# Two entry low-rank products in one loop, and the next head's products issued at a head's end

## What was changed

Both entry products run in one loop over the input tiles: for each tile the three banks of "lo" and three further banks (5 to 7) of "glo". Their low weight parts are made by GpSimd instead of VectorE, and ScalarE rounds their weights after the norm's root and not before it. The weights of head 0 are loaded and split without waiting for "glo". The decay product takes all 128 rows of its operands, the added ones zero, instead of 16; the sample token's values are taken from the rounded parts, in two rows, and no longer in fp32 from one column. Within a head's end, the next head's decay product, sample values and value tiles 0, 1 and 2 are issued between the sample token's outer product, its output and the norm; at the last head's end the first 15 products of the first pair's keys stand there. ScalarE and VectorE get the next head's steps in matching places.

```diff
+    jobs = [("norm", FULL), ("lo", FULL)]
+    jobs += [(("g decay", 0), FULL)]
     for h in range(GH):
-        jobs += [(("g decay", h), FULL), (("g K", h), FULL), (("g Q", h), ONE)] + \
-                [(("g gate", h, vt), ONE) for vt in range(VT)] + [(("g norm", h), ONE)]
+        jobs += [(("g K", h), FULL), (("g Q", h), ONE)] + [(("g gate", h, vt), ONE) for vt in range(VT)]
+        if h + 1 < GH:
+            jobs += [(("g decay", h + 1), FULL)]
+        jobs += [(("g norm", h), ONE)]
     for i in range(NP):
         jobs += [((job, i), FULL) for job in ("K", "W", "A", "N", "V")]
...
+        X_PARTS = rounded("x_parts", xh_at, 2 * KT, XC)
+        XH, XL = X_PARTS[:, 0:KT, :], X_PARTS[:, KT:2 * KT, :]
         WKH, WKL = rounded("wk_high", ws_at, D), rounded("wk_low", ws_at + 1024, D)
...
+            for n, (low, weight, high) in enumerate(((WKL, N_WLO, WKH), (WGL, N_WGLO, WGH))):
+                pool.wait_ge(w_hi, n + 1)
+                nc.gpsimd.tensor_tensor(low[:, 0:D], weight, high[:, 0:D].bitcast(F32), ALU.subtract).then_inc(entry_low, 1)
+            pool.wait_ge(entry_low, 2)
+            nc.gpsimd.memset(GA2, 0.0).then_inc(g_clear, 1)
...
             for h in range(GH):
+                if h == GH - 1:
+                    pair_low(0, "V")
                 pool.wait_ge(g_sp, h * (NG + 1) + 1)
                 if h:
                     pool.wait_ge(g_stored, 32 * h)
                 pool.dma_start(GS0, gla_s[h, :, :]).then_inc(gs_loaded, 16)
-                if h == GH - 1:
-                    pair_low(0)
...
-            pe.wait_ge(w_lo_ready, SPLIT["lo"])
-            for b in FULL:
-                for kt in range(KT):
-                    if b == 0:
-                        pe.wait_ge(x_lo, kt + 1)
+            pe.wait_ge(entry_low, 1)
+            for kt in range(KT):
+                pe.wait_ge(x_lo, kt + 1)
+                for b in FULL:
                     wide("lo", b, kt, WKH, WKL)
-            pe.wait_ge(w_lo_ready, SPLIT["glo"])
-            for b in FULL:
-                for kt in range(KT):
-                    wide("glo", b, kt, WVH, WVL)
+                if kt == 0:
+                    pe.wait_ge(entry_low, 2)
+                k = slice(kt * P, kt * P + P)
+                for b, (c0, n) in enumerate(XB):
+                    last = split_mm(bank[5 + b][:, 0:n], WGH[:, k], WGL[:, k], XH[:, kt, c0:c0 + n],
+                                    XL[:, kt, c0:c0 + n], kt == 0, kt == KT - 1)
+                    if kt == KT - 1:
+                        last.then_inc(glo_done, 1)
             pe.wait_ge(con_loaded, 16)
             pe.wait_ge(own_ready, 1)
...
-            for h in range(GH):
+            def decay(h):
+                if h == 0:
+                    pe.wait_ge(glo_ready, 3)
                 pe.wait_ge(gw_loaded["A2"], h * 16 + 16)
                 for b, (c0, n) in enumerate(TB):
                     pe.wait_ge(out_of[b], JOB[b, ("g decay", h)] - 1)
-                    mm(bank[b][:, 0:n], GA2[0:16, :], GLO[0:16, c0:c0 + n], True, True).then_inc(done[b], 1)
-
+                    mm(bank[b][:, 0:n], GA2, GLO[:, c0:c0 + n], True, True).then_inc(done[b], 1)
...
+            def sample_values(h):
+                pe.wait_ge(w_lo_ready, LOW["g V", h])
                 if h:
                     pe.wait_ge(g_v, h * (NG + 1))
+                    pe.wait_ge(g_sp, h * (NG + 1))
                 for kt in range(KT):
-                    last = mm(bank[3][0:1, 0:DV], XO[:, kt, RC - 2:RC - 1],
-                              WB[:, G_V + kt * DV:G_V + (kt + 1) * DV], kt == 0, kt == KT - 1)
+                    v = slice(kt * DV, kt * DV + DV)
+                    both = X_PARTS.rearrange("p (s k) x -> p s k x", s=2)[:, :, kt, T]
+                    mm(bank[3][0:2, 0:DV], both, WVH[:, v], kt == 0, False)
+                    last = mm(bank[3][0:2, 0:DV], both, WVL[:, v], False, kt == KT - 1)
                 last.then_inc(g_vps, 1)
-                pe.wait_ge(w_lo_ready, SPLIT["g V", h])
...
+            def values(h, tt):
+                if tt >= 1:
+                    pe.wait_ge(g_v, h * (NG + 1) + tt)
+                t = slice(tt * P, tt * P + P)
+                for kt in range(KT):
+                    v = slice(kt * DV, kt * DV + DV)
+                    out = bank[4 - tt % 2][:, 0:DV]
+                    mm(out, XH[:, kt, t], WVH[:, v], kt == 0, False)
+                    mm(out, XL[:, kt, t], WVH[:, v], False, False)
+                    last = mm(out, XH[:, kt, t], WVL[:, v], False, kt == KT - 1)
+                last.then_inc(g_vps, 1)
+
...
+            def meanwhile(h, n):
+
+                if h + 1 < GH:
+                    if n == 0:
+                        decay(h + 1)
+                        sample_values(h + 1)
+                    values(h + 1, n)
+                else:
+                    for m in range(5 * n, 5 * n + 5):
+                        projection(0, m)
...
+            def gla_head(h):
+                if h == 0:
+                    sample_values(0)
+                for tt in range(3 if h else 0, NG):
+                    values(h, tt)
+                    if h == 0 and tt == 1:
+                        decay(0)
+                pe.wait_ge(w_lo_ready, LOW["g K", h])
                 for b in FULL:
                     for kt in range(KT):
...
-                mm(bank[6][0:1, DV:DV + P], GK_[:, T:TS], IDF, True, True).then_inc(g_kst, 1)
+                mm(bank[6][0:2, DV:DV + P], GK_[:, T:TS].to_broadcast([P, 2]), IDF, True, True).then_inc(g_kst, 1)
                 pe.wait_ge(g_ksm, h + 1)
-                mm(bank[5][:, 0:DV], GKS[0:1, :], VSM[0:1, :], True, True).then_inc(g_out, 1)
+                mm(bank[5][:, 0:DV], GKS[0:2, :], VSM[0:2, :], True, True).then_inc(g_out, 1)
+                meanwhile(h, 0)
                 pe.wait_ge(g_s1, h + 1)
                 for vt in range(VT):
                     last = mm(bank[6][:, vt:vt + 1], GS0[:, vt * P:(vt + 1) * P], GQ_[:, OWN:NO], True, True)
                 last.then_inc(g_os, 1)
+                meanwhile(h, 1)
                 pe.wait_ge(g_sq, h + 1)
                 pe.wait_ge(out_of[2], JOB[2, ("g norm", h)] - 1)
                 for vt in range(VT):
                     last = mm(bank[2][:, 0:NO], ONES, GSQ[:, vt, :], vt == 0, vt == VT - 1)
                 last.then_inc(done[2], 1)
-
...
+                meanwhile(h, 2)
+
+            for h in range(GH):
+                gla_head(h)
...
-            weight_high("lo", WKH, N_WLO, D, lo_w_loaded, 32, None, 0)
-            weight_high("glo", WVH, N_WGLO, D, lo_w_loaded, 32, None, 0)
...
+            weight_high("lo", WKH, N_WLO, D, lo_w_loaded, 32, None, 0)
+            weight_high("glo", WGH, N_WGLO, D, lo_w_loaded, 32, None, 0)
...
+            gla_high_values(0)
...
+                act.wait_ge(glo_done, b + 1)
+                nc.scalar.copy(GLO[:, c0:c0 + n], bank[5 + b][:, 0:n]).then_inc(glo_ready, 1)
...
+                nc.scalar.copy(VSM[0:2, :], bank[3][0:2, 0:DV]).then_inc(g_v, 1)
...
+                if h + 1 < GH:
+                    gla_high_values(h + 1)
+                else:
+                    pair_high(0, "V")
...
                 else:
                     pair_high(0, "K")
-                    pair_high(0, "V")
...
+                act.wait_ge(g_kst, h + 1)
+                nc.scalar.copy(GKS[0:2, :], bank[6][0:2, DV:DV + P]).then_inc(g_ksm, 1)
...
+                if h + 1 < GH:
+                    decay_exponents(h + 1)
+                    sample_values_out(h + 1)
+                    values_out(h + 1, 0)
...
+                if h + 1 < GH:
+                    values_out(h + 1, 1)
...
+                if h + 1 < GH:
+                    decays(h + 1)
+                    for tt in (2, 3):
+                        values_out(h + 1, tt)
...
-            weight_low("lo", WKL, N_WLO, WKH, D)
-            weight_low("glo", WVL, N_WGLO, WVH, D)
...
+            gla_low_values(0)
...
+                if h + 1 < GH:
+                    log_decays(h + 1)
                 dve.wait_ge(gs_loaded, h * 16 + 16)
                 dve.wait_ge(g_out, h + 1)
                 V_.scalar_tensor_tensor(GS0, GS0, GAS, bank[5][:, 0:DV], ALU.mult, ALU.add).then_inc(g_s1, 1)
                 if h + 1 < GH:
-                    gla_low(h + 1)
...
+                    gla_low_keys(h + 1)
+                    decay_sums(h + 1)
+                else:
+                    dve.wait_ge(w_hi, SPLIT["K", 0])
+                    V_.tensor_tensor(WKL[:, 0:D], WB[:, W_K:W_V], WKH[:, 0:D].bitcast(F32), ALU.subtract
+                                     ).then_inc(pair_lo, 1)
+                gla_merge(h)
```

More of the change, by code:

```diff
@@ L109 @@
 SPLITS = ["lo", "glo"] + [(w, h) for h in range(GH) for w in ("g V", "g K")] + \
-         [(w, i) for i in range(NP) for w in "KV"]
+         [("V", 0), ("K", 0)] + [(w, i) for i in range(1, NP) for w in "KV"]
 SPLIT = {key: n + 1 for n, key in enumerate(SPLITS)}
+LOW = {key: n + 1 for n, key in enumerate(SPLITS[2:])}
```

(119 more changed lines are left out.)

41 lines of the change are left out of this document (17 added, 24 removed).

## The program it belongs to

```python
SEQ, D_MODEL = 1024, 1024          # and one sample token per core
GLA_HEADS, GLA_DK, GLA_DV, GLA_GATE_RANK = 4, 128, 256, 16

proj = xn @ lp['w_in']
shifted = token_shift(proj[..., :N_SHIFT], prev @ lp['w_in'][:, :N_SHIFT], lp['mu'])
r, k, v, w_lo, a_lo = split_cols(shifted, SHIFT_SIZES)                 # w_lo, a_lo: 64 columns each
gq, gk, gv, g_lo, gate_a, gate_b = split_cols(proj[..., N_SHIFT:], REST_SIZES)
...
log_a = jax.nn.log_sigmoid((g_lo @ lp['gla_a2'] + lp['gla_ab'])) / GLA_GATE_NORMALIZER
# GLA, per head: S_t = diag(exp(log_a_t)) S_(t-1) + k_t^T v_t ;  o_t = q_t S_t
o_g = o_g * lax.rsqrt(jnp.mean(o_g * o_g, axis=-1, keepdims=True) + GLA_NORM_EPS) * lp['gla_g']
```

## Where the time went without the edit

| | |
|---|---|
| Time before, median of 3 runs | 1169.69 us (1154.16 to 1189.13) |
| The profiled execution's own time | 1157.58 us |
| Its span on the slowest core (core 3) | 1155.8 us |
| Spans of the 8 cores | 1136.8 to 1155.8 us |
| TensorE busy (matmul) | 1040.9 us, 90% of the span |
| VectorE, ScalarE, GpSimd busy | 472.4, 322.0, 142.7 us |
| Chain of work that ended last | TensorE 76%, VectorE 10%, ScalarE 4%, DMA 3% |
| ScalarE, timeline: cast of the first entry weight | starts at 24.76 us, after 3.57 us idle behind the DMA of the weight of "glo" |

### Profiler output for the unedited kernel

The page is one execution under the profiler, slowest core; times in us unless marked ns, Lnnn a source line. Parts: engine busy times, 40 slices in busy tenths (PEclk is TensorE's granted clock), DMA queues, the critical chain, the costliest instruction groups (busy, mean ns, idle before and its releaser), DMA issues.

```text
span 1155.8 us, 27238 instructions; the slowest of 8 cores (1136.8 to 1155.8 us)
## 1 busy us (share of the span) xinstructions
PE 1040.9 (90%) x12400; PEld 906.0 (78%) x12400; DVE 472.4 (41%) x1044; ACT 322.0 (28%) x552; POOL 142.7 (12%) x84
## 2 busy tenths in 40 slices
PE   5599998989889999899998998999899958689997
PEld 3479696969779869868777787788698658589997
DVE  0730606051425456455544545465654553310001
ACT  4341414141235043143233331441331420110010
POOL 0000000000104121132032031121211310000000
PEclk9599898989878989889989899899889877599999
DMA  8040302120102112013022031111111046179742
GB/s 247 5 160 1 109 16 69 55 88 19 48 14 72 39 58 41 23 58 62 8 68 47 3 82 38 59 26 39 58 35 30 3 101 235 48 220 338 280 151 70
DMA packets 73620, 90.23 MB, mean 78 GB/s; under 512 B 54160, under 2 KB 56416, under 8 KB 71328
## 3 DMA queue, kind: packets, MB, share of 16 engines
q1 hardware_dynamic: 72416, 85.84, 24.4%
q0 software_dynamic: 1088, 2.64, 0.7%
HBM read 80.06 MB, written 8.40 MB: 77 GB/s over the span
## 4 chain that ended last, share of the span: by engine, by line
PE 76%; DVE 10%; issue 5%; ACT 4%; DMA 3%; SPq 1%; DVEq 0%; ACTq 0%
PE bank L569 74%; ACT phase L1025 2%; DMA gram_relay<-phase 1%; DMA phase<-gram_relay 1%; DVE phase L1450 1%; DVE x_low L1327 1%; ACT L1021 1%; DVE phase L1445 1%; DVE phase L1330 1%; PE bank L832 1%; DMA phase<-in_w_glo 1%; ACT wv_high L1032 1%; DVE phase L1461 1%; DVE phase L1342 1%; SPq L401 1%
## 5 line engine op out<-in xcount | busy, mean ns | idle before, releaser
L569 PEld LDWEIGHTS bank<-phase 64*64 64x64 f32 (+3 forms) x4504 | 184.1, 145 | 96.8 <-issue 43.8
L569 PE MATMUL bank<-phase 64*64 64x64 f32 (+3 forms) x4504 | 231.9, 240 | 30.7 <-DVE phase L1461 14.1
L569 PE MATMUL bank<-phase,kept 64*64 64x64 f32 (+2 forms) x2368 | 215.5, 267 | 13.5 <-ACT phase L1025 10.5
L569 PEld LDWEIGHTS bank<-phase,kept 64*64 64x64 f32 (+1 forms) x2368 | 183.8, 169 | 29.4 <-issue 7.5
L569 PE MATMUL bank<-kept 128*128 128x129 f32 (+5 forms) x816 | 159.2, 339 | 18.3 <-ACT phase L1025 8.6
L569 PEld LDWEIGHTS bank<-kept 128*128 128x128 f32 (+3 forms) x816 | 110.4, 196 | 50.4 <-issue 18.8
L569 PE MATMUL bank<-x_high,wk_high 128*128 128x342 f32 x312 | 110.2, 353 | 19.9 <-DVE x_low L1327 17.2
L569 PE MATMUL bank<-kept,phase 64*64 64x64 f32 (+2 forms) x2072 | 96.6, 236 | 22.0 <-issue 21.5
L1025 ACT ACTIVATE phase<-bank,kept 128x342 f32<-128x342 f32 (+2 forms) x120 | 61.9, 535 | 189.6 <-PE bank L569 188.1
L569 PEld LDWEIGHTS bank<-kept,phase 64*64 64x64 f32 (+2 forms) x2072 | 88.9, 150 | 26.1 <-issue 24.4
L569 PE MATMUL bank<-x_low,wk_high 128*128 128x342 f32 x312 | 103.5, 332 | 0.0
(11 more groups left out here) (150 smaller groups left out, 1231.0 us busy)
## 6 DMA issues: line engine op xcount, KB each, us to landing
kept<-in_w_gu SPq DMA_DIRECT2D x44, 512.0 KB, 16.7
kept<-in_w_pair SPq DMA_DIRECT2D x32, 512.0 KB, 4.8
kept<-in_w_d SPq DMA_DIRECT2D x8, 1408.0 KB, 9.1
kept<-in_w_gla SPq DMA_DIRECT2D x8, 1024.0 KB, 5.1
phase<-in_xT SPq DMA_DIRECT2D x8, 513.0 KB, 9.5
kept<-in_w_gla SPq DMA_DIRECT2D x8, 512.0 KB, 5.5
gram_relay<-phase SPq DMA_DIRECT2D x16, 256.0 KB, 3.9
kept<-in_w_o SPq DMA_DIRECT2D x8, 512.0 KB, 9.0
```

The lines of the kernel that those rows point to most:

```text
L569: return nc.tensor.matmul(out, lhsT, rhs, start=start, stop=stop)
```

## Forecast, written ahead of the run

TensorE, busy for 90% of the span and working in program order, was taken as the bound. Entry 15, heads' ends 22 and last head 7 summed to 44 us, from 1157.6 to 1114; predicted 1115 us, range 1098 to 1140.

## Measured

The kernel now needs 5.4% less time.

The changed kernel took 1123.24 us (median of 4 runs, 1102.76 to 1129.95) against 1168.40 us of the kernel before (median of 4 runs). The ratio is 0.9458, with a 95% interval of 0.9291 to 0.9624: 5.4% faster. The profiled execution took 1102.76 us against 1157.58, and the slowest core is core 3 again, with a span of 1101.0 us.

What follows compares the result with a forecast made beforehand.

Steps and rivals of the forecast that it cites:

- The entry: Entry products before head 0: done at about 56 us instead of 71, no waiting for tiles; 15 us counted.
- The start was forecast 2 us earlier: Start of the entry products: 2 us earlier, since the norm no longer waits behind a weight's DMA.
- where 56 was forecast: End of the entry products: after 4 us at 1.2 GHz and 21 us at 2.4 GHz, about 56 us.
- The value tiles' waits for ScalarE: Head 0 after the entry: ScalarE's evacuations cost 2 to 3 us of waits.
- The heads' ends: Last output product to next head's first value tile: 7 us instead of 14.6, 7.5 us at each of three ends.
- if the clock stays up: Heads' ends: condition under which decay products and sample values need 1.9 us each, other small products 1.6 us.
- the waits that remain: Heads' ends: about 1.5 us of TensorE waits left within the 7 us.
- The last head: Last GLA head: 6 us from moving GpSimd's two weight subtractions apart, 1 us from the filled end; 7 us.
- The 1 us counted for filling the last end: End of the last head: 1 us gained from the filled end.
- The forecast of the other side: Value tiles: TensorE stalls behind ScalarE's decay steps, 1.2 GHz costs 23 us per head, 1180 us; slower by over 2%: 0.02.
- the 1114 of the sum: Whole kernel: 44 us off the profiled execution's 1157.6 us, with RWKV pairs and feed-forward layer unchanged.

## Looking back

### Why the prediction was right, and where it was mis-sized

The forecast was 1115 us in a range of 1098 to 1140, and a faster kernel with a chance of 0.93. The kernel took 1123.24 us as a median, 0.9458 of the kernel before. That the median lies so near 1115 is partly luck: the forecast was counted from the profiled execution of 1157.58 us, and its counterpart is 1102.76 us, a gain of 54.8 us where 44 were forecast, near the low end of the range.

**The main cause.** TensorE came through the entry and the four GLA heads in 50.3 us less, up to the start of the RWKV pairs (337.5 to 287.2 us, medians of 8 cores), and nothing changed after it (804.7 and 804.6 us). It waited less, and ran less at 1.2 GHz. Three parts were shown by putting them back: with the entry products bank by bank again the end of head 0 came 13.0 us later; with the next head's products behind the norm and the old operand forms the heads' periods were those of the kernel before, 8.65 us longer each and 26 us in three (61.1 and 61.3 us); with both of GpSimd's subtractions back beside VectorE's state updates the last head took 6.0 us more, of which 3.0 us are left at the start of the RWKV pairs.

**The entry (forecast 15 us, measured 16.3).** The mechanism held: with 18 products to each arriving tile TensorE is not idle once among the 144. With the loop alone put back bank by bank, TensorE waited 1.11 us before each tile at a clock of 0.50, and the end of head 0 came 13.0 us later. The sum of 15 came out near, but through steps that missed and cancelled. The start was forecast 2 us earlier, since the norm no longer waits for a weight's DMA; on the slowest core the first product came at 33.6 us, where it was 33.0 (medians 33.2 and 33.0). VectorE did take up the first tile's split earlier, at 30.97 us and not at 31.63, but GpSimd's two new subtractions lie on its work for the first tiles, as VectorE's timeline of the changed kernel shows, with GpSimd's below it:

```profile
30.97 2.54 DVE L1405 TENSOR_TENSOR x_parts<-phase,x_parts 128x1026 fp32r<-128x1026 f32 x1 [0.76 <-ACT x_parts L1113]
33.43 3.40 DVE L1408 SCALAR_TENSOR_TENSOR phase<-phase,kept 128x1025 f32<-128x1025 f32 x1
36.75 1.22 DVE L1405 TENSOR_TENSOR x_parts<-phase,x_parts 128x1026 fp32r<-128x1026 f32 x1
37.88 1.28 DVE L1408 SCALAR_TENSOR_TENSOR phase<-phase,kept 128x1025 f32<-128x1025 f32 x1
```

```profile
29.12 3.30 POOL L518 TENSOR_TENSOR wk_low<-phase,wk_high 128x1024 fp32r<-128x1024 f32 x1 [28.67 <-ACT wk_high L1076]
32.38 3.36 POOL L518 TENSOR_TENSOR wglo_low<-phase,wglo_high 128x1024 fp32r<-128x1024 f32 x1
```

The steps of 1.22 and 1.28 us took 2.54 and 3.40 while GpSimd subtracted. The first of them put off TensorE's first product by 1.3 us, and since TensorE was never idle from there on, the end of the entry as well (58.9 us, where 56 was forecast). The second cost nothing: TensorE came to the second tile at 38.87 us, and it was ready at 37.97. What made up for it was not in the sum. The value tiles' waits for ScalarE were counted as 2 to 3 us of new cost, but the kernel before had 2.1 us of them too, and the changed one 1.6. And head 0 takes the new sample values as well: 5.2 us of decay product and sample values stood between the entry and the first value tile, and 1.9 us of sample values are left there, with the decay product behind the second value tile. With the old forms put back, the way from the first entry product to the end of head 0 was 2.3 us longer (79.5 and 77.2 us, medians). From that first product the gain is 15.0 us (92.2 to 77.2); the rest of the 16.3 is a spread in the cores' starts, 31.0 to 37.7 us before and 29.8 to 33.6 after.

**The heads' ends (forecast 7.5 us each, measured 8.65).** The forecast rested on "if the clock stays up", and it did: 1.00 at the ends on all 8 cores, where it was 0.65. The mis-sized term is the waits that remain, put at 1.5 us: one of 0.67 us is left, which is 0.8 of the 1.15 us that the forecast was short. The forecast did not say what holds the clock up, and that was not the filling alone. The period from one head's end to the next, medians of 8 cores in us:

| | old operand forms | 16-row decay, new sample values | new operand forms |
|---|---|---|---|
| next head's products after the norm | 61.1 | 58.3 | 55.8 |
| next head's products between the sample token's steps | 56.0 | not run | 52.65 |

The kernel before had 61.3. Filling is worth 5.1 us with the old forms and 3.2 with the new ones; the forms are worth 5.3 us without filling and 3.4 with it. Between the last two heads' ends the filled kernel with the old forms took 54.4 us as a median, so there the forms are worth only 1.7. All these numbers but the changed kernel's 52.65 are medians of ends that differ, by whether the clock fell and for how long. In the changed kernel it stayed at 1.00 at all 24 ends; with the ends filled and the old forms kept, at 10 of 24 (period 54.4 us); with the new forms and nothing filled, at 3 of 24 (54.2 us); in the kernel before and with neither, at none.

These counts part the gain. At a clock of 1.00 the waits that filling removes cost 1.5 us (54.2 against 52.65), and the old forms 1.7 us by their length (54.4 against 52.65: the sample values take 3.61 us in fp32 from one column at that clock). By difference, an estimate that takes the two to add up, the other 5.4 of the 8.65 us are what the low clock cost. Both parts of the change held it off. With the old forms TensorE waited 0.68 us and no more at a filled end, while it ran the outer product from one row, the 16-row decay product and the fp32 sample values from one column, and on core 4 the mean clock was still 0.67. So the waits alone do not set the clock, and reordering alone would have left 3.4 of the 8.65 us. Small products alone did not bring the clock down either: at the entry of the kernel before, 5.2 us of the 16-row decay product and the one-column sample values ran at 1.00 (71.0 to 76.2 us), right behind full-size products and with TensorE busy for 5.14 of them. What decides between two like ends stays open.

**The last head (forecast 7 us, measured 8.1).** Its period fell by 15.4 us, 6.8 more than the others', and the stretch behind it by 1.4. With both weight splits back on GpSimd its period rose by 6.0 us and a VectorE step of 0.35 us took 4.89, as it did in the kernel before:

```profile
302.01 4.97 DVE L1395 TENSOR_SCALAR phase<-phase,kept 128x256 f32<-128x256 f32 x1
```

```profile
302.17 2.35 POOL L507 TENSOR_TENSOR wk_low<-kept,wk_high 128x1024 fp32r<-128x1024 f32 x1
304.47 2.35 POOL L507 TENSOR_TENSOR wv_low<-kept,wv_high 128x1024 fp32r<-128x1024 f32 x1
```

By the Trainium skill, "SBUF — State Buffer", section "SBUF: two separate sides", VectorE and GpSimd share a pair of SBUF ports as a lock that one instruction holds to its end, while the other engine is blocked. The trace agrees that the step was blocked, but it was held through both of GpSimd's subtractions of 2.35 us and not through one. The 1 us counted for filling the last end was not there: that stretch takes 19.1 us unfilled and 19.4 filled. The key products put there need a split that VectorE makes behind the sample state, and TensorE waits 1.79 us for it (273.06 us in the timeline of the changed kernel).

**The forecast of the other side** (the clock stays low through the value tiles, 1180 us) did not happen in any run: even where the clock fell, it was back with the first value tiles.

**The total.** The terms gave 44 us and the marks 50.3; the heads' ends make 4 us of the difference (26 for 22), the entry 1.3 and the last head 1.1. The profiled execution, 1102.76 us, is 11 below the 1114 of the sum. On core 3 the way to the receptance mark fell by 49.5 us, 5.5 more than the sum; the other 5.3 us are core 3's time behind that mark, 818.9 and 813.6 us. The other cores moved there by 3 to 12 us either way with unchanged code, and their median not at all, so this is not a gain of the change.

### What to carry to other kernels

Where a product over a contraction waits for its input tile by tile, give each arriving tile all the work that can use it, in as many banks as are free, and not one bank's. When filling a dependent chain with the next stage's products, read the granted clock afterwards: reordering and operand form were worth about the same here (3.2 and 3.4 us a head, each on top of the other), and a stretch with a single wait of 0.68 us still ran in part at 1.2 GHz. Read it on every core and at every repeat, since like stretches came out differently. Before a small job goes to GpSimd because it is idle, look at what VectorE does in the same microseconds.

### What the runs showed of the hardware that was not expected

- With a single wait of 0.68 us the clock fell at 14 of 24 ends when the products around it used one row, one column or 16 rows (mean clock 0.67 on core 4, 1.00 on core 6), and at none of 24 behind a wait of 0.67 us when they had 2 rows or columns in rounded parts and a decay product of 128 rows. Filling up 16 rows to 128 with zeros made the decay product hardly shorter (3.62 and 3.78 us at the low clock) and the unfilled head 2.5 us shorter.
- A VectorE step with its operands in SBUF and not in a bank was held through two GpSimd instructions in a row (4.89 us for 0.35), and not just through the one under way. At the entry the two engines held each other up in turn: GpSimd's subtractions took 3.30 and 3.36 us for 2.35, VectorE's split 2.54 for 1.22 and its scaling 3.40 for 1.28, and each ended about its own undisturbed length behind the end of the other engine's instruction.
